# First phase of a three-layer block on one core: transposes before the modulation, modulation as per-partition columns, one decay row a head

## The edit

- The order of the four 512-column slices is shift, scale, shift, scale (0, 2, 1, 3). Each row of 2x512 is transposed to columns, `shift` and `scale` of 128x8x2; norm_mix is transposed to a column as well and multiplied into `scale`.
- x is scaled by its own 1/rms only, transposed between the chunks of the product, and copied to `xT`. Modulation is then one pass with a scale and a bias per partition, for each of the 8 blocks of 128 channels: ScalarE writes `hTh` (128x512 and 128x256), VectorE writes the same value to `hf` and subtracts.
- The decays of all heads are computed at once on 4 partitions, one row of 1790 values a head; GpSimd does masks and sums. In `phase_heads`, GpSimd copies a head's row 128 times from DRAM to DRAM, each copy one place on, and the strip is read from there by two DMAs instead of one.
- x is loaded after the first chunk of w_mod has landed, and the 1.5 MB array of distances is no longer loaded whole.

```diff
-                for sl in range(SL):
-                    pe.wait_ge(row_ready, sl + 1)
...
-                        pe.matmul(pT[n % 4][:, :], ident[0:2, s:s + 1].to_broadcast([2, P]), brow[:, sl * H:(sl + 1) * H],
-                                  start=True, stop=True).then_inc(md_row, 1)
-                pe.wait_ge(md_in, 2 * SL)
-                for tb in range(NTOK):
-                    pe.wait_ge(h_ready, tb + 1)
...
+    SLICES = (0, 2, 1, 3)
+    ROW_AFTER, TOK_AFTER = {2: (0,), 4: (1,), 7: (2, 3)}, {2: (0,), 3: (1, 2), 4: (3, 4), 5: (5,)}
...
+                def transpose_row(i):
...
+                    for j in range(4):
+                        k = 4 * sl + j
+                        last = pe.transpose(pr[i % 2][:, 2 * k:2 * k + 2], brow[:, k * P:(k + 1) * P], ident[0:2, 0:2])
...
+                def transpose_x(tb):
+                    pe.wait_ge(scaled, tb + 1)
...
                     mm.then_inc(chunk_used, 1)
+                    for i in ROW_AFTER.get(c, ()):
+                        transpose_row(i)
+                    for tb in TOK_AFTER.get(c, ()):
+                        transpose_x(tb)
...
             def _(act):
...
+                act.wait_ge(w_in[0], 16)
                 for tb in range(NTOK):
...
                     act.dma_start(xt[:, tb, :], src).then_inc(x_in[tb], 16)
...
+                act.wait_ge(lg, 1)
+                act.wait_ge(s_dist, 16 * 8)
+                for s in range(4):
+                    part = slice(OFF[s], OFF[s] + (XV if s < 2 else CV))
+                    last = act.activation(ex[:, part], dist[:, part], ACT.Exp, scale=t[:, 7, s % 2:s % 2 + 1])
+                last.then_inc(e_ready, 1)
                 for tb in range(NTOK):
+                    squares(tb)
...
+                for k in range(KT):
+                    act.wait_ge(columns, 4 if k >= 4 else 2)
+                    act.activation(hTh[:, k, 0:SEQ], xT[:, k, 0:SEQ], ACT.Identity, scale=scale[:, k, 0:1], bias=shift[:, k, 0:1])
+                    act.activation(hTh[:, k, SEQ:], xT[:, k, SEQ:], ACT.Identity, scale=scale[:, k, 1:2], bias=shift[:, k, 1:2]
+                                   ).then_inc(hi, 1)
...
             def _(pool):
...
+                for tb in range(NTOK):
+                    pool.wait_ge(ms, tb + 1)
+                    pool.tensor_tensor(rs[:, tb:tb + 1], ss[:, tb:tb + 1], minus_half[:, 0:1], ALU.pow).then_inc(rs_ready, 1)
...
             def _(dve):
...
+                def normed(tb):
+                    dve.wait_ge(rs_ready, tb + 1)
+                    dve.tensor_scalar(xt[:, tb, :], xt[:, tb, :], rs[:, tb:tb + 1], None, ALU.mult).then_inc(scaled, 1)
...
+                def low_part(k):
...
+                    own.inc(dve.tensor_scalar(hf[:, k % 2, 0:SEQ], xT[:, k, 0:SEQ], scale[:, k, 0:1], shift[:, k, 0:1],
+                                              ALU.mult, ALU.add))
+                    own.inc(dve.tensor_scalar(hf[:, k % 2, SEQ:], xT[:, k, SEQ:], scale[:, k, 1:2], shift[:, k, 1:2],
+                                              ALU.mult, ALU.add))
+                    own.after(dve)
+                    dve.wait_ge(hi, k + 1)
+                    dve.tensor_tensor(hTl[:, k], hf[:, k % 2], f(hTh[:, k]), ALU.subtract).then_inc(lo, 1)
...
+                low_part(0)
+                low_part(1)
+                row(2)
+                low_part(2)
+                low_part(3)
+                row(3)
+                column(2)
+                column(3)
+                dve.wait_ge(columns, 4)
+                for k in range(4, KT):
+                    low_part(k)
...
# phase_heads
-                            sp.dma_start(strip[:], scr["strips"][bass.ds(h, 1)].rearrange("o p w -> (o p) w")
-                                         ).then_inc(strip_in, 16)
+                            sp.wait_ge(strips_made, h * 16 + 16)
+                            shifted = scr["strips"][bass.ds(h, 1), P - 1:P - 1 + P * VEC].rearrange("o (p q) -> (o p) q", q=VEC)
+                            sp.dma_start(strip[:, 0:XR], shifted[:, 0:XR]).then_inc(strip_in, 16)
+                            sp.dma_start(strip[:, XR:], shifted[:, XV:XV + CR]).then_inc(strip_in, 16)
...
+                    pool.dma_start(scr["strips"][bass.ds(h, 1)].rearrange("o (p q) -> (o p) q", q=VEC + 1)[:, 0:VEC],
+                                   scr["decays"][bass.ds(h, 1)].to_broadcast([P, VEC])).then_inc(strips_made, 16)
...
-                    dve.wait_ge(strip_in, h * 16 + 16)
+                    dve.wait_ge(strip_in, h * 32 + 32)
```

More of the change, by code:

```diff
@@ L41 @@
 STRIPS = XR + CR
+XV, CV = XR + P - 1, CR + P - 1
+VEC = XV + CV
 H = 512
@@ L98, in phase_first @@
     NCH = 2 * SL
-    EW = 2 * XR + 2 * CR
+    SLICES = (0, 2, 1, 3)
+    ROW_AFTER, TOK_AFTER = {2: (0,), 4: (1,), 7: (2, 3)}, {2: (0,), 3: (1, 2), 4: (3, 4), 5: (5,)}
+    OFF = (0, XV, 2 * XV, 2 * XV + CV)
     with ExitStack() as ctx:
         sb, sem, banks = alloc(nc, ctx, "first")
-        crow, csilu = sb("crow", [2 * KT, P]), sb("csilu", [2 * KT, P])
         wm = sb("wm", [P, 4, 4, H])
+        xt, xT = sb("xt", [P, NTOK, D]), sb("xT", [P, KT, NTOK * P])
+        hf, junk = sb("hf", [P, 2, NTOK * P]), sb("junk", [P, D])
+        crow, csilu, nrow = sb("crow", [2 * KT, P]), sb("csilu", [2 * KT, P]), sb("nrow", [KT, P])
@@ L104, in phase_first @@
         brow = sb("brow", [2, 2 * D])
[L105 to L109, removed]
+        shift, scale, ncol = sb("shift", [P, KT, 2]), sb("scale", [P, KT, 2]), sb("ncol", [P, KT, 1])
+        dist, ex = sb("dist", [HEADS, 2 * VEC]), sb("ex", [HEADS, 2 * VEC])
@@ L110, in phase_first @@
+        vec, mask = sb("vec", [HEADS, VEC]), sb("mask", [HEADS, 2 * XV])
+        dl, t = sb("dl", [HEADS, 2]), sb("t", [HEADS, 8, 2])
         ss, rs = sb("ss", [P, NTOK]), sb("rs", [P, NTOK])
-        pm, pc, pT = banks("pm", 2), banks("pc", 1)[0], banks("pT", 4)
-        s_c, s_id, s_b, s_dist, s_dl = (sem(n) for n in ("c_in", "id_in", "b_in", "dist_in", "dl_in"))
+        pm, pT = banks("pm", 2), banks("pT", 4)
+        pr = banks("pr", 2)
+        pc = pr[1]
+        s_c, s_n, s_id, s_b, s_dist, s_dl = (sem(n) for n in ("c_in", "norm_in", "id_in", "b_in", "dist_in", "dl_in"))
@@ L113, in phase_first @@
         w_in = [sem(f"w_in{i}") for i in range(NCH)]
[L114 to L117, removed]
+        s_silu, s_cT, s_cTs, s_ncol, half_ok = sem("c_silu"), sem("c_transposed"), sem("cT_ready"), sem("norm_column"), sem("minus_half")
@@ L118, in phase_first @@
+        chunk_used, row_ready, row_T, columns = sem("chunk_used"), sem("row_ready"), sem("row_transposed"), sem("columns_ready")
+        dv, lg, e_ready, vec_ready = sem("dve_steps"), sem("log_decay"), sem("exps_ready"), sem("decays_ready")
+        masked = sem("masked")
+        s_exp, vec_out = sem("exp_abs"), sem("decays_out")
         x_in = [sem(f"x_in{i}") for i in range(NTOK)]
-        md_in, nm_in, sq, ms, rs_ready = sem("mod_rows_spread"), sem("norm_row_in"), sem("squares"), sem("mean_square"), sem("rs_ready")
@@ L120, in phase_first @@
-        w1_in = sem("head_weights_in")
-        h_ready, tr, hi, lo = sem("h_ready"), sem("transposed"), sem("hi_ready"), sem("lo_ready")
+        sq, ms, rs_ready, scaled = sem("squares"), sem("mean_square"), sem("rs_ready"), sem("x_scaled")
+        tr, copied_a, copied_d = sem("x_transposed"), sem("xT_by_act"), sem("xT_by_dve")
+        hi, lo, w1_in = sem("hi_ready"), sem("lo_ready"), sem("head_weights_in")
         w_view = a["w_mod"][0].rearrange("(b k p) n -> b p k n", p=P, k=4)
@@ L133, in _ @@
                         sp.wait_ge(chunk_used, c - 3)
-                    sp.dma_start(wm[:, c % 4], w_view[c % 2, :, :, (c // 2) * H:(c // 2 + 1) * H]).then_inc(w_in[c], 16)
+                    sl = SLICES[c // 2]
+                    sp.dma_start(wm[:, c % 4], w_view[c % 2, :, :, sl * H:(sl + 1) * H]).then_inc(w_in[c], 16)
                 w1 = a["ret_w_in"].rearrange("o (k p) n -> p (o k) n", p=P)
@@ L147, in _ @@
                 pe.transpose(pc[:, 0:2 * KT], csilu[:], ident[0:2 * KT, 0:2 * KT]).then_inc(s_cT, 1)
+                pe.wait_ge(s_n, 16)
+                pe.transpose(pc[:, 2 * KT:3 * KT], nrow[:], ident[0:KT, 0:KT]).then_inc(s_cT, 1)
                 pe.wait_ge(s_cTs, 1)
+                def transpose_row(i):
+                    sl = SLICES[i]
+                    pe.wait_ge(row_ready, i + 1)
+                    if i % 2:
+                        pe.wait_ge(s_ncol, 1)
+                    if i >= 2:
+                        pe.wait_ge(columns, i - 1)
+                    for j in range(4):
+                        k = 4 * sl + j
+                        last = pe.transpose(pr[i % 2][:, 2 * k:2 * k + 2], brow[:, k * P:(k + 1) * P], ident[0:2, 0:2])
+                    last.then_inc(row_T, 1)
+                def transpose_x(tb):
+                    pe.wait_ge(scaled, tb + 1)
+                    if tb >= 2:
+                        pe.wait_ge(copied_a, tb - 1)
```

(170 more changed lines are left out.)

## The program it belongs to

```python
mx = jnp.split(silu(c)     @ w_mod[0] + b_mod[0], 6, axis=-1)
mc = jnp.split(silu(c_ctx) @ w_mod[0] + b_mod[0], 6, axis=-1)
hx = _rmsnorm(x, norm_mix[0])   * (1 + mx[1]) + mx[0]      # _modulate(., shift, scale)
hc = _rmsnorm(ctx, norm_mix[0]) * (1 + mc[1]) + mc[0]
log_g = jax.nn.log_sigmoid(decay_logit)                    # (2 directions, 4 heads)
qx, kx, vx, gx = jnp.split(hx @ w_in, [D, 2 * D, 4 * D], axis=-1)
# scores of a head are multiplied by exp(log_g * distance) forward plus backward
```

## Where the time went without the edit

| what | before |
|---|---|
| median of 3 runs | 2057.64 us (2055.61 to 2060.07) |
| the profiled execution, its own time | 2055.4 us |
| its span in the profile | 2053.7 us |
| mean granted TensorE clock | 0.952 |
| PE busy, of the span | 1893.7 us, 92% |
| VectorE busy, of the span | 1546.8 us, 75% |
| ScalarE busy, of the span | 1081.9 us, 53% |
| moved by DMA in the first 60 us | 18.98 MB, mean 316 GB/s |

### One profiled run, no edit

The page is one execution under the profiler, slowest core; times in us unless marked ns, Lnnn a source line. Parts: engine busy times, 40 slices in busy tenths (PEclk is TensorE's granted clock), DMA queues, the critical chain, the costliest instruction groups (busy, mean ns, idle before and its releaser), DMA issues. The chain is left out here.

```text
span 2053.7 us, 26363 instructions
## 1 busy us (share of the span) xinstructions
PE 1893.7 (92%) x8522; PEld 1527.1 (74%) x8522; DVE 1546.8 (75%) x1515; ACT 1081.9 (53%) x1004; POOL 161.8 (8%) x209
## 2 busy tenths in 40 slices
PE   6699999999969799999999999688899999999993
PEld 1477778787758678888888888577688888888882
DVE  4774856757432678989999999545898989898985
ACT  4313232222331367777777777433577777777762
POOL 0012221121200110000000000200200000000002
PEclk9699999999989699999999999798999999999996
DMA  9275656657362399999999997421999999999994
GB/s 366 98 240 148 208 183 202 205 174 255 92 266 86 123 397 400 382 402 383 402 383 401 394 395 320 174 84 44 410 404 386 393 391 394 391 394 399 388 389 153
DMA packets 137840, 600.72 MB, mean 293 GB/s; under 512 B 15376, under 2 KB 27576, under 8 KB 87501
## 3 DMA queue, kind: packets, MB, share of 16 engines
q1 hardware_dynamic: 113658, 516.88, 64.6%
q0 software_dynamic: 10896, 38.32, 5.7%
q10 hardware_dynamic: 13252, 45.11, 5.5%
HBM read 547.27 MB, written 52.99 MB: 292 GB/s over the span
## 5 line engine op out<-in xcount | busy, mean ns | idle before, releaser
L1297 DVE TENSOR_TENSOR moe_wl<-raw,moe_wh 128x2048 fp32r<-128x2048 f32 x388 | 874.2, 2288 | 78.5 <-ACT moe_wh L1211 73.0
L1211 ACT ACTIVATE moe_wh<-raw 128x2048 fp32r<-128x2048 f32 x388 | 720.7, 1911 | 144.1 <-PE moe_pg L326 97.7
L324 PE MATMUL moe_pg<-moe_wh,moe_xh 128*128 128x512 f32 x528 | 209.2, 396 | 3.5 <-DVE moe_xl L1303 1.7
L324 PE MATMUL heads_pj<-heads_wh,hTh 128*128 128x512 f32 (+1 forms) x512 | 197.4, 386 | 11.5 <-DVE heads_wl L673 6.1
L326 PE MATMUL moe_pg<-moe_wh,moe_xl 128*128 128x512 f32 x528 | 206.3, 391 | 0.0
L325 PE MATMUL moe_pg<-moe_wl,moe_xh 128*128 128x512 f32 x528 | 205.4, 389 | 0.0
L324 PE MATMUL moe_pd<-moe_wh,moe_hh 128*128 128x512 f32 x512 | 202.6, 396 | 0.0
L324 PE MATMUL moe_pu<-moe_wh,moe_xh 128*128 128x512 f32 x512 | 202.6, 396 | 0.0
L326 PE MATMUL moe_pd<-moe_wh,moe_hl 128*128 128x512 f32 x512 | 200.1, 391 | 0.0
L326 PE MATMUL moe_pu<-moe_wh,moe_xl 128*128 128x512 f32 x512 | 200.1, 391 | 0.0
L325 PE MATMUL moe_pu<-moe_wl,moe_xh 128*128 128x512 f32 x512 | 199.1, 389 | 0.0
(11 more groups left out here) (298 smaller groups left out, 2792.5 us busy)
## 6 DMA issues: line engine op xcount, KB each, us to landing
raw<-in_moe_w_gate_dram SPq DMA_DIRECT2D x132, 1024.0 KB, 8.0
raw<-in_moe_w_up_dram SPq DMA_DIRECT2D x128, 1024.0 KB, 8.4
raw<-in_moe_w_down_dram SPq DMA_DIRECT2D x128, 1024.0 KB, 9.3
head_raw<-in_w_mod_dram SPq DMA_DIRECT2D x80, 512.0 KB, 4.6
ys_scr<-tok ACTq DMA_DIRECT2D x34, 512.0 KB, 8.2
head_raw<-in_ret_w_in_dram SPq DMA_DIRECT2D x32, 512.0 KB, 4.9
tok<-xs_scr ACTq DMA_DIRECT2D x32, 512.0 KB, 8.7
xs_scr<-heads_zero POOLq DMA_DIRECT2D x25, 512.0 KB, 7.3
```

The costliest lines, as they stand in the source:

```text
L324: pe.matmul(out, lhs[0], rhs[0], start=start, stop=False)
L1211: act.activation(wh[:, c % RING:c % RING + 2], raw[:, c % RAW:c % RAW + 2], ACT.Copy).then_inc(hi, 1)
L1297: dve.tensor_tensor(wl[:, c % RING:c % RING + 2], raw[:, c % RAW:c % RAW + 2], f(wh[:, c % RING:c % RING + 2]), ALU.subtract).then_inc(lo, 1)
```

## Measured

New time over old: 0.9945, so faster.

The kernel after takes 2046.12 us (median of 4, 2045.21 to 2048.69), the kernel before 2057.35 us (median of 4): 11.2 us less, ratio 0.9945, 95% interval 0.9933 to 0.9957. The forecast was 2038.5 us, and its range of 2031 to 2046 just misses the median.

What follows compares the result with a forecast made beforehand. The first phase was taken as a serial chain: product ending near 54 us, eight low parts of 15 us together and perhaps 2 us more, ending near 65.5 instead of 84.4. The 19 us saved gave 2038.5 us, 80% range 2031 to 2046.

Steps and rivals of the forecast that it cites:

- the copy from DRAM to DRAM ahead of it has over 40 us of slack: Heads: strip loaded at 135.4 us, first used at 183.1 us, so the copy ahead of it has over 40 us to spare.
- nothing after the first phase has more or less to do: After the first phase: work unchanged, so the 19 us gained there should reach the kernel's end.
- the strongest way to no gain: Heads: slow copies hold the weight queue over 5 us each, about 2060 us; 0.04 for within 0.2%, 0.02 for slower.
- forecast 19 us less: First phase: ends near 65.5 us instead of 84.4.
- The order of the chain: First phase: TensorE's product with transposes of x between its chunks, then eight low parts on VectorE, 15 us together.
- The log decay was expected at 17.5 us: First phase, ScalarE: gets the log decay at about 17.5 us as before, then four exps of about 4 us.
- x scaled from 25 us on: First phase: scaling of x starts about 25 us, after the exps and six squares of about 1.25 us with read-out.
- The last transposes were expected near 48 us: First phase, TensorE: last transpose of x near 48 us, with one wait for x.
- 24.5 us for those 56: First phase, TensorE: 56 of the 64 product instructions take 24.5 us.
- six groups of eight transposes at 2 us: First phase, TensorE: six groups of transposes of x between product chunks, 2 us each.
- the forecast's own 54 and 65.5: First phase: last product chunk ends near 54 us, the phase near 65.5 us.
- A low part was put at 1.85 us: First phase, VectorE: each of eight low parts, 768 elements computed and 768 subtracted a partition at 1.2 ns, takes 1.85 us.

## Afterwards

### Why the prediction missed

**The main cause.** The change shortens the first phase by 22.9 us and lengthens the four heads of the retention mixer behind it by 13.3 us. The second comes from one instruction: GpSimd's 0.9 MB copy from DRAM to DRAM, issued in each head while pieces of w_mod are on their way that VectorE needs at once. With all four copies moved to the end of the first phase the kernel took 2035.2 us instead of 2046.1; with a copy of the same size and shape added to the kernel before, that one went from 2057.7 to 2068.6 us.

**The step that failed: "the copy from DRAM to DRAM ahead of it has over 40 us of slack", and so "nothing after the first phase has more or less to do".** The slack is real. The strip of decay factors that the copy feeds was never waited for. But the slack of the copy's consumer says nothing on its neighbours. The copy and the loads of w_mod share the DMA engines: the 512 KB loads beside the first copy took 8.1 us (median) from issue to landing, at the same place before 4.7. VectorE's wait for w_mod in heads 2 to 4 went from 19.9 to 31.3 us. VectorE then makes the low part of the values v late, and TensorE's waits for it there went from 1.7 to 7.1 us. With the copy added to the kernel before, these two were 32.9 and 6.8 us; with the copies moved to the first phase, 23.3 and 1.2. The median over all 80 loads of w_mod in the heads is no measure of it: 4.6 us before, 6.4 in the changed kernel, but 4.6 again in the kernel before with the copy added.

Around those waits, of up to 2.6 us, the granted clock fell to 1.2 GHz, for 3.4 us in the second head and 6.8 us in the third. Heads 1 and 4, without such a stretch behind the wait, lost 2.2 and 2.3 us; heads 2 and 3 lost 3.8 and 5.2, about the same and half the stretch on top. Over all four heads the waits for v grew by 7.4 us (1.7 to 9.1), and half of the 10.2 us at half clock is another 5.1: together 12.5 of the 13.3 us. By the Trainium skill (TensorE: Matmul & The Clock Gate, What's actually happening) 1.2 GHz is the resting state, and activity releases the engine from it. The trace agrees in this: one stretch began within a wait of TensorE and the other 1.5 us behind one, and both ended under matmuls, which then started every 0.23 us instead of 0.43. But a wait of 2.30 us in the fourth head had none behind it.

**It is the moment, not the traffic.** With one copy a head still among the heads, but issued behind the multiplies of the gates, where VectorE waits for no load of w_mod, the kernel took 2034.9 us, with as many bytes moved in the heads as in the changed kernel.

**The outlook that was right in kind.** The prediction named as the strongest way to no gain that the copies would hold up the queue that feeds the weights, at over 5 us a head, and left 6% for a gain of less than 0.2%. The kind was right. Measured it was 3.3 us a head on average, and it belonged in the sum.

**The first phase: forecast 19 us less, measured 22.9.** The order of the chain was right: product with transposes in it, then eight low parts on VectorE. The times in it were not.

The forecast kept the times of before for the start. The log decay was expected at 17.5 us and x scaled from 25 us on; with 1.5 MB of distances and 3 MB of x no longer ahead of the small loads, the exps began at 12.6 us, the first x was scaled at 19.1, and the product began at 8.2 us where it had begun at 17.8. The last transposes were expected near 48 us and ended at 43.4; the product ended at 50.3 us, not 54.

Two more errors hid each other, and that was luck. In the kernel before, the first eight of the product's 64 instructions came first and the other 56 began at 23.6 us. With 24.5 us for those 56 and six groups of eight transposes at 2 us, the forecast's own terms, the product would end at about 60 us, not 54: the time of the first eight was left out. But a group took 1.1 us, not 2. The 2 us were read where the granted clock was 1.2 GHz (0.50 of full speed, 64 to 84 us before), and here the transposes ran at 2.4 GHz behind a busy product. With the distances and x loaded first again, the product ran from 17.9 to 54.3 us and the phase ended at 65.5 us, just the forecast's own 54 and 65.5.

A low part was put at 1.85 us and takes 1.77. It was worked out at 1.2 ns an element for both of its halves, though an instruction with a scalar and no second tensor can be faster: scaling x takes 0.75 us for 1024 elements a partition, against 1.23 us for a multiply or add of two tensors before. That is as the Trainium skill has it (VectorE: DVE Perf Modes, Mode 2×_2P): an fp32 operation with one source tensor, in SBUF, can use both read ports. Little of it reaches the low part, whose first half is two short instructions of 512 and 256 elements: they take 0.89 us of the 1.77.

**How much is order and how much the earlier start.** With the array of distances and x loaded first again, the product started at 17.9 us instead of 8.2, and the phase ended only 4.0 us later. So of the 22.9 us about 4 come from the early start, which the forecast had left out, and about 19, as forecast, from doing the transposes and norms before the modulation rows are there.

**Without the copy at that moment the forecast would have held.** 2035.2 and 2034.9 us lie within 4 us of the forecast's 2038.5, and below it, as the first phase gave 3.9 us more than forecast.

Not settled: the profiled execution of the changed kernel shows a last gain of 6.6 us in its span, where the heads' end shows 9.6 and the medians 11.2. It was the longest of four. From the first load behind the heads to the end it takes 1483.9 us, the kernel before 1480.9, and the three other kernels with the new first phase 1485.1 to 1486.8. All four of them have another 3.4 us at half clock between 1450 and 1480 us, which neither kernel with the old first phase has at that stage of its work. So "nothing after the first phase has more or less to do" may have missed a few microseconds there too; with one profile of each kernel that stays open.

### What to carry to other kernels

A transfer that has slack itself can still take DMA time from one that has none: before moving bytes into a busy stage, look for what is in flight at the moment of issue and who waits for it, and issue them where the DMA row shows idle slices or where nobody waits for the loads beside them. Once a stage's last steps need nothing from a slow product, do them under it; the stage then ends a short tail behind the product, here 11.2 us, whether the product began at 8.2 or at 17.9 us. A wait of 2 to 3 us on TensorE can cost its own length and a spell at half clock on top, as it did in two heads of four.

### What the runs showed of the hardware

- A 0.9 MB copy from DRAM to DRAM, issued by GpSimd, took 7.2 us (median) beside urgent weight loads and 5.9 us at the quieter moment, and the 512 KB loads beside the first one landed after 8.1 us (median), where the kernel before had 4.7.
- Waits of TensorE of 2.25 and 2.55 us came with stretches of 3.4 and 6.8 us at half clock; one of 2.30 us, and the longest for v before, of 1.1 us, had none.
- `pow` of one value a partition on GpSimd takes 0.98 to 0.99 us alone, and 1.36 us for six values before: splitting it by tokens costs nearly the whole instruction each time, but here it ran under other work.
